# Where the second norm's scale is summed and turned: output projection, or second half of the value products

### What is the reference?

```python
mod = silu(c) @ ada_w + ada_b
sh1, sc1, gt1, sh2, sc2, gt2 = split(mod, 6)
h = rms_norm(x, norm_mix_g) * (1.0 + sc1) + sh1
q, k, v, g = split(h @ w_in)
o = rms_norm(retention_scan(rotate(q), rotate(k), v))
x = x + (1.0 + gt1) * ((silu(g) * o) @ w_out)
h = rms_norm(x, norm_mlp_g) * (1.0 + sc2) + sh2
x = x + (1.0 + gt2) * (square(relu(h @ w1)) @ w2)
return rms_norm(x, final_norm_g)
```

### What does the change do?

TensorE's sum of `sc2` moves from behind the second `turn_heads` to behind pair 0's last value product, and its transposes move to behind pair 1's sixth. ScalarE's copy and VectorE's two small operations move with them, and the banks change from 7 and 6 to 3 and 4. These are written by the second `turn_heads`, which therefore waits for `mods2_done`.

```diff
-        SC2_BANKS, SH2_BANK = (7, 6), 4
+        SC2_BANKS, SH2_BANK = (3, 4), 4
...
             o_square(0)
             o_square(1)
+            act.wait_ge(scale2_acc, 1)
+            act.activation(scale2_rows[:, :], bank[SC2_BANKS[0]][:, 0:2 * P], ACT.Copy).then_inc(scale2_read, 1)
             weights_hi(W_OUT + 1, 1)
...
             zt_high(2)
             zt_high(3)
-            act.wait_ge(scale2_acc, 1)
-            act.activation(scale2_rows[:, :], bank[SC2_BANKS[0]][:, 0:2 * P], ACT.Copy).then_inc(scale2_read, 1)
             weights_hi(W_OUT + 7, VT - 7)
...
             make_z(0)
             make_z(1)
+
+            dve.wait_ge(mod_cols_done, 1)
+            turned = bank[SC2_BANKS[1]][:, 0:2 * P].rearrange("p (c g q) -> p g c q", g=GROUPS, q=QUAD)[:, :, :, 0]
+            v.tensor_tensor(gains[:, 1, :].rearrange("p (g c) -> p g c", g=GROUPS), turned,
+                            bias1[:, 1, :].rearrange("p (g c) -> p g c", g=GROUPS), ALU.add).then_inc(mods2_done, 1)
+            dve.wait_ge(mods2_done, 1)
+            v.tensor_tensor(gains[:, 1, :], gains[:, 1, :], gain32[:, 1, :], ALU.mult).then_inc(mods2_done, 1)
             zt_low(0)
...
-            weights_lo(W_OUT + 6, 1)
-
-            dve.wait_ge(mod_cols_done, 1)
...
-            weights_lo(W_OUT + 7, VT - 7)
+            weights_lo(W_OUT + 6, VT - 6)
             weights_lo(W_MLP, 2)
...
             head_outputs(0, range(4, KT))
-            head_outputs(1, range(4, 7))
-            turn_heads((0, 1))
-            head_outputs(1, (7,))
-            mix_out(range(4))
-            turn_heads((2, 3))
-
             pe.wait_ge(mod_added, summed_through(("mod", SC2, KT - 1)))
             for g in range(GROUPS):
                 last = mm(bank[SC2_BANKS[0]][g * QUAD:(g + 1) * QUAD, 0:2 * P], ones[:, 0:QUAD], sc2_sum[:, 2 * P * g:2 * P * (g + 1)],
                           start=True, stop=True)
             last.then_inc(scale2_acc, 1)
-            mix_out(range(4, 6))
+            head_outputs(1, range(4, 6))
             pe.wait_ge(scale2_read, 1)
             for c in range(2):
                 last = nc.tensor.transpose(bank[SC2_BANKS[1]][:, chunk(c)], scale2_rows[:, chunk(c)], ident[:, :])
             last.then_inc(mod_cols_done, 1)
-            mix_out(range(6, VT - 4))
+            head_outputs(1, (6,))
+            turn_heads((0, 1))
+            head_outputs(1, (7,))
+            mix_out(range(4))
+            pe.wait_ge(mods2_done, 1)
+            turn_heads((2, 3))
+            mix_out(range(4, VT - 4))
```

### What does the profiler show before the change?

The page is one execution under the profiler, slowest core; times in us unless marked ns, Lnnn a source line. Parts: engine busy times, 40 slices in busy tenths (PEclk is TensorE's granted clock), DMA queues, the critical chain, the costliest instruction groups (busy, mean ns, idle before and its releaser), DMA issues.

```text
span 371.2 us, 4953 instructions; the slowest of 8 cores (368.4 to 371.2 us)
## 1 busy us (share of the span) xinstructions
PE 353.6 (95%) x1808; PEld 290.4 (78%) x1808; DVE 310.1 (84%) x400; ACT 216.8 (58%) x309; POOL 44.5 (12%) x35
## 2 busy tenths in 40 slices
PE   0999999999999999999999999999999999999993
PEld 0887777888888887899888888877877888888883
DVE  0558675889999999938999799789969998898885
ACT  1657243721013576756532398698389996987942
POOL 0102000077433920000000000020000000000000
PEclk9999999999999999999999999999999999999997
DMA  7999999723579999999599999979999999999921
GB/s 183 312 320 337 325 324 289 265 97 113 161 237 279 321 331 329 343 306 323 180 288 315 349 331 338 308 252 281 332 341 343 329 310 318 342 332 332 296 97 57
DMA packets 29052, 104.52 MB, mean 282 GB/s; under 512 B 3490, under 2 KB 3746, under 8 KB 28900
## 3 DMA queue, kind: packets, MB, share of 16 engines
q1 hardware_dynamic: 28228, 102.60, 85.0%
q0 software_dynamic: 368, 1.31, 1.1%
q10 hardware_dynamic: 432, 0.30, 0.3%
HBM read 103.67 MB, written 0.52 MB: 281 GB/s over the span
## 4 chain that ended last, share of the span: by engine, by line
PE 65%; issue 26%; DVE 3%; DMA 2%; POOL 1%; ACT 1%; POOLq 0%; ACTq 0%; DVEq 0%
PE bank L1262 18%; PE bank L1264 18%; PE bank L1263 18%; PE bank L1502 4%; PE bank L1286 3%; DMA vecs<-vec_in 2%; PE bank L1313 2%; DVE wsplit L809 2%; PE bank L1302 1%; DVE zt L809 1%; PE bank L1296 1%; PE bank L1514 1%; PE bank L1462 0%; POOL o_sq L489 0%; DVE z L1124 0%
## 5 line engine op out<-in xcount | busy, mean ns | idle before, releaser
L538 ACT ACTIVATE wsplit<-stage 128x1024 fp32r<-128x1024 f32 x51 | 53.0, 1061 | 49.5 <-DMA stage<-weights_in 34.3
L809 DVE TENSOR_TENSOR wsplit<-stage,wsplit 128x1024 fp32r<-128x1024 f32 x51 | 63.0, 1267 | 6.4 <-ACT wsplit L538 6.1
L1262 PE MATMUL bank<-xt,wsplit 128*128 128x512 f32 x128 | 51.4, 402 | 0.8 <-DVE xt L880 0.8
L1264 PE MATMUL bank<-xt,wsplit 128*128 128x512 f32 x128 | 49.9, 390 | 0.0
L1263 PE MATMUL bank<-xt,wsplit 128*128 128x512 f32 x128 | 49.9, 390 | 0.0
L809 DVE TENSOR_TENSOR wsplit<-mlp_stage,wsplit 128x1024 fp32r<-128x1024 f32 x31 | 35.8, 1216 | 0.8 <-ACT wsplit L538 0.8
L538 ACT ACTIVATE wsplit<-mlp_stage 128x1024 fp32r<-128x1024 f32 x31 | 31.3, 1058 | 2.2 <-PE bank L1264 1.8
L1262 PEld LDWEIGHTS bank<-xt,wsplit 128*128 128x128 f32 x128 | 24.0, 188 | 7.6 <-issue 1.8
L1264 PEld LDWEIGHTS bank<-xt,wsplit 128*128 128x128 f32 x128 | 24.0, 188 | 5.2
L809 DVE TENSOR_TENSOR wsplit<-rows_stage,wsplit 128x1024 fp32r<-128x1024 f32 x23 | 27.2, 1218 | 0.7
L1263 PEld LDWEIGHTS bank<-xt,wsplit 128*128 128x128 f32 x128 | 24.1, 188 | 4.4
(11 more groups left out here) (211 smaller groups left out, 761.6 us busy)
## 6 DMA issues: line engine op xcount, KB each, us to landing
stage<-weights_in SPq DMA_DIRECT2D x51, 512.0 KB, 14.1
mlp_stage<-weights_in SPq DMA_DIRECT2D x31, 512.0 KB, 17.9
stage<-mod_in SPq DMA_DIRECT2D x23, 512.0 KB, 13.2
rows_stage<-weights_in SPq DMA_DIRECT2D x23, 512.0 KB, 16.6
keys_stage<-mod_in SPq DMA_DIRECT2D x11, 512.0 KB, 14.1
zt_stage<-weights_in SPq DMA_DIRECT2D x11, 512.0 KB, 12.7
stage<-xtok_in SPq DMA_DIRECT2D x7, 512.0 KB, 14.0
x_stage<-weights_in SPq DMA_DIRECT2D x6, 512.0 KB, 11.4
```

Of the source, the lines that this page charges most:

```text
L538: act.activation(split_part(s, 0), staged_unit(p), ACT.Copy).then_inc(hi_made, 1)
L809: return v.tensor_tensor(into, value, high.bitcast(F32), ALU.subtract)
L1262: mm(into, stationary(0), moving(0), start=start, stop=False)
L1264: return mm(into, stationary(1), moving(0), start=False, stop=stop)
```

### What were the times without the change?

| what | before |
|---|---|
| time, median of 3 runs | 372.16 us |
| time of the profiled execution | 372.95 us |
| its span, slowest core (core 7) | 371.2 us |
| spans of the 8 cores | 368.4 to 371.2 us |
| granted clock of TensorE, core 7 | 0.994 |
| PE busy | 353.6 us (95%) |
| DVE busy | 310.1 us (84%) |
| ACT busy | 216.8 us (58%) |
| POOL busy | 44.5 us (12%) |
| waits of PE between 215 and 295 us | 0.5 us, on DVE's `wsplit` |

### What was predicted before the run?

The prediction took TensorE to bound the kernel and added the moved sum and transposes to the old time: 372.16 + 0.64 + 0.38 = 373.2 us, range 371.7 to 374.2 us, with 0.8 chance of staying within 0.5%.

### Did it help?

Change in run time: +0.22%.

The changed kernel takes 373.19 us (median of 21 runs) against 372.38 us for the kernel before (median of 21 runs beside them): a ratio of 1.0022, with a 95% interval of 1.0016 to 1.0028. It is slower by 0.8 us, a difference small but clear of the noise.

The account below looks back on a forecast made before the run.

Parts of the forecast that it names:

- TensorE bounds the kernel where the change acts: Between 215 and 295 us TensorE waits only 0.5 us in all, so moving the sum and transposes takes no work off.
- The first turning of heads starts about 1.0 us later: Sum (0.64 us) and transposes (0.38 us) now precede the first turning, at 240.64 us before, and start it about 1.0 us later.
- The chain over ScalarE, GpSimd and VectorE moves with the turning: Work from the first turning to the seventh unit's low part, done at 253.34 us, also comes about 1.0 us later.
- New waits of 0.5 us for the fifth unit and 0.7 us for the seventh: In the output projection TensorE should wait about 0.5 and 0.7 us for VectorE's low parts of these units.
- Behind the seventh unit nothing is saved: After the seventh unit, starting about 253.5 + 1.0 us, TensorE stays the bound and the shift reaches the end.
- The added wait for the gains costs nothing: Ahead of the second turning, the wait should be free, as the gains are ready some 8 us earlier.
- The strongest way to the other side: ScalarE and VectorE slack keeps the chain in place; waits of 0.25 us and some tenths vanish: 371.7 us, no separate chance.

### Why was the prediction right?

**The main cause of the measured 0.8 us.** The change puts about 1 us of TensorE's work (the sum of `sc2` and its transposes) ahead of the first turning of heads. A chain over three engines follows that turning: ScalarE's split of what was turned, two weight units and the squares of heads 2 and 3, VectorE's mean, GpSimd's root, VectorE's product with the gate, and VectorE's low parts up to the seventh output unit. Before, the sum and the transposes lay beside this chain, in time in which TensorE would otherwise have waited for VectorE; now they stand ahead of it. Every link moved by 1.05 us, from the turning to the product with the gate, and the seventh unit, for whose low part TensorE waits in both kernels, moved by 1.04 us. TensorE, freed of that work in the output projection, waited there instead: 0.52 us for the fifth unit and 0.46 us for the seventh, against a single 0.25 us before. With the work put behind the first turning, at places where its results are ready in time, the undisturbed cores took 369.2 us, against 370.2 us for the change and 369.4 us for the kernel before on the same chip. With the work left where the change has it and only VectorE's low parts taken earlier, they took 369.3 us. The standard error of each of these four is about 0.1 us. The traces say the same when what differs between cores ahead of this stretch is left out. From ScalarE's square of head 0 to the end of the span the undisturbed cores took 134.4 to 134.6 us before and 135.2 to 135.6 us with the change, but 134.2 us (two cores) with the work behind the first turning, and 134.2 to 134.4 us on nine of ten cores (134.7 us on one) with only VectorE's low parts earlier. Both of these kernels keep the new banks and the added wait for the gains, so neither of those is the cause.

The queues of ScalarE and VectorE are why the whole chain moves. ScalarE waits 3.08 us for the turning although it has weight units to split behind it. The Trainium skill (PSUM — Partial Sum Buffer, section Engine vs sequencer instructions) says that the queues of ScalarE, VectorE and GpSimd are strictly first in, first out. The traces agree: in the stretch around the output projection the rows of these engines stand in the order of their lists, and VectorE sat 1.47 us ahead of two operations of 0.17 us in the run in which their input came late, with other work behind them.

**Point by point.**

- *TensorE bounds the kernel where the change acts, so no work leaves the path.* Right that nothing was won, but for this stretch the reason is another. Before, the chain that ended last runs from the first turning over ScalarE, VectorE and GpSimd to the seventh unit (241.27 to 253.35 us), and the moved work was not on it. The change put it there, with 0.57 us for the sum and 0.22 us for the transposes.
- *The first turning starts about 1.0 us later, as the sum (0.64 us) and the transposes (0.38 us) stand ahead of it.* Right in the total, 1.05 us, but the parts are not those two numbers. Starts in the trace of the changed kernel show it. The sum's successor begins 0.57 us after the sum (235.86 to 236.43 us), and the transposes' only 0.13 us after them (239.29 to 239.42 us). A row's duration contains the tail that overlaps the next. Most of the rest are seams: the matmul behind either is followed after 0.33 and 0.32 us instead of 0.23 us, and the first of the sum starts 0.32 us after the last product. That makes 0.98 us; the last 0.07 us is spread over the products between, which start 0.230 us apart where they had 0.227 us before.
- *The chain over ScalarE, GpSimd and VectorE moves with the turning.* Right, to 0.01 us.
- *New waits of 0.5 us for the fifth unit and 0.7 us for the seventh.* The first was 0.52 us. The second was mis-sized: 0.46 us. The forecast took the rows' full 0.64 and 0.38 us as time won in the projection. From the second turning to the seventh unit TensorE took 5.02 us in both kernels (248.47 to 253.49 us and 248.72 to 253.74 us) while its waits grew by 0.73 us, so that is what the two had occupied there and not 1.02 us. The next start came 0.59 us after the sum, and a pair of transposes occupies less than its row in the old place too: with VectorE in time the next matmul starts 0.13 us after them (252.03 to 252.16 us on core 0 of the kernel before with only VectorE's order altered). The end does not hang on this term, because the seventh unit's start is set by when its low part is ready.
- *Behind the seventh unit nothing is saved.* Wrong, by 0.19 us: from that unit to the end of the projection it took 13.96 us before (253.49 to 267.45) and 13.77 us after (253.74 to 267.51). What fits is this. VectorE's two small operations took it from 253.27 to 253.56 us, in a stretch in which it has no gap up to 266 us, and now stand in idle time. Before, VectorE ended the last output unit's low part at 263.86 us and TensorE has a seam there (a start 0.27 us after the one before, at 263.92 us, and the next 0.33 us later); after, there is none. This was read from the traces alone; no run moved the two operations by themselves. The three other kernels in which they are out of that stretch have the same saving: 13.74 and 13.70 us with the work between the turnings (transposes one unit and two units ahead of the second turning), and 13.73 us with VectorE's low parts earlier.
- *The added wait for the gains costs nothing.* Right. They are ready at 240.08 us and the second turning starts at 248.72 us.
- *The strongest way to the other side: ScalarE and VectorE have slack, the chain stays, 371.7 us.* This did not happen. They have idle time ahead of the turning (3.08 and 2.09 us), and VectorE has 0.60 us while it waits for GpSimd, a link of the same chain. Behind a later turning none of it lets the chain catch up. It becomes slack only if later work is put there, which is what taking VectorE's low parts earlier did (369.3 us).

The predicted 373.2 us is the measured 373.19 us to within the noise, but partly by luck, as two misses cancel: the predicted shift of 1.02 us was added to the old median of 372.16 us, while the fuller measurement has a shift of 0.8 us on top of 372.38 us.

### What carries over to other kernels?

Small work of the bounding engine isn't free to move just because that engine hardly idles: ask which chains on other engines start at a point behind the new place and end in something the bounding engine must wait for. Put such work after the instruction that releases the longest chain and before the one that consumes its end, and check that its own consumers, in their ordered queues, don't come to it early. When engines feed each other in a ring, compare the starts of the links against a common event in both traces: a shift that is equal at every link names the place where it entered.

### What did the runs show of the hardware that wasn't expected?

- Two transposes of 128x128 have a row of 0.38 us, but the next matmul of 512 columns starts 0.13 us after them; eight matmuls of the sum have a row of 0.64 us, and the next starts after 0.57 us. Behind such a switch to another kind of product the first matmul of 512 columns is followed about 0.1 us later than usual (after 0.33 us instead of 0.23 us).
- The same two operations of VectorE on 128x8, 0.17 us each, cost nothing where VectorE idles, go with a wait of 1.47 us where their input is late, and go with about 0.2 us of lost time at TensorE in a stretch of 13 us in which VectorE has no gap (the link between the two is read from the traces, not tested by a run of its own).
